# A hybrid mixer and expert trunk: the loop at the front of each layer in another order, and layer 1's residual addition on VectorE

### Which function is being tuned?

```python
m = (sc @ mod_w[i] + mod_b[i])            # modulation rows, 6 x 1024, for latent and context
h = modulate(rms_norm(x, norm1_g[i]), m[:, 0], m[:, 1])
p = h @ w_in[i]
ckv = rms_norm(p[..., KV_OFF:KR_OFF], kv_a_norm_g); kv = einsum('blr,rhe->blhe', ckv, w_ukv)
cq  = rms_norm(p[..., Q_OFF:CONV_OFF], q_a_norm_g); q  = einsum('blr,rhe->blhe', cq, w_uq)
q, k = rms_norm(q, q_norm_g), rms_norm(k, k_norm_g)     # per head, then rotated
...
x = x + m[:, 5] * grouped_moe(h2, ...)    # the previous layer's end: two experts' rows per token
```

### Which lines change?

In the loop of the front, TensorE transposes tile i+1 ahead of the projection of tile i, and takes the modulation slabs of layer 0 in three portions per step instead of one. ScalarE's evacuation is cut in two (queries, keys), and the pieces of ScalarE and VectorE stand in another order. In layer 1 VectorE adds the gated sum to x itself, and Pool no longer does.

```diff
+                def mod_beside(n):
+                    if l == 0:
+                        mod_turns(min(MOD_DONE[0, 0] + n, MOD_DONE[0, TURNS - 1]))
                 rows_up(0)
                 for i in range(AT + 1):
+                    if i + 1 < AT:
+                        rows_up(i + 1)
+                    mod_beside(6 * i + 1)
                     if i < AT:
                         project(i)
+                    mod_beside(6 * i + 3)
                     if i >= 1:
                         latent_T(i - 1)
-                    if i + 1 < AT:
-                        rows_up(i + 1)
-                    if i >= 1:
                         heads_up(i - 1)
-                    if l == 0:
-                        mod_turns(min(MOD_DONE[0, 0] + (6, 16, 21, 26, 32)[min(i, 4)], MOD_DONE[0, TURNS - 1]))
+                    mod_beside(6 * i + 6)
...
                 for i in range(-3, AT + 2):          # ScalarE
+                    if 0 <= i + 1 < AT:
+                        modulated(i + 1)
+                    if 0 <= i - 2 < AT:
+                        head_roots(i - 2)
+                    if 0 <= i + 1 < AT:
+                        modulated_hi(i + 1)
+                    if 0 <= i + 2 < AT:
+                        squares(i + 2)
                     if l and i + 3 < AT:
                         weighted(i + 3)
-                    if 0 <= i + 2 < AT:
-                        squares(i + 2)
-                    if 0 <= i - 2 < AT:
-                        head_roots(i - 2)
-                    if 0 <= i + 2 < AT:
-                        root(i + 2)
                     if 0 <= i - 1 < AT:
                         latent_rows(i - 1)
                     if 0 <= i < AT:
                         latent_squares(i)
-                    if 0 <= i + 1 < AT:
-                        modulated(i + 1)
+                    if 0 <= i - 1 < AT:
+                        queries_out(i - 1)
+                    if 0 <= i + 2 < AT:
+                        root(i + 2)
                     if 0 <= i < AT:
                         latent_roots(i)
-                    if 0 <= i + 1 < AT:
-                        modulated_hi(i + 1)
                     if 0 <= i - 1 < AT:
-                        evacuate(i - 1)
+                        keys_out(i - 1)
...
                     stt(y, yg[t % 2][1], gw[1][:, t:t + 1], y, ALU.mult, ALU.add).then_inc(S("yg_free"), 1)
                     dve.wait_ge(S("yg_free"), at("yg_free", l - 1, t + 1))
-                    tt(y, y, grow[:, v, :], ALU.mult).then_inc(S("y_g"), 1)
+                    link(tt(y, y, grow[:, v, :], ALU.mult))
+                    tt(x_t[:, t, :], x_t[:, t, :], y, ALU.add).then_inc(S("x_new"), 1)
...
                 for i in range(-3, AT + 2):          # VectorE
-                    if l == 0 and i in (2, 5):
-                        mod_rows_out(0, 1 if i == 2 else 2, bank(7))
-                    if l and i + 3 < AT:
-                        summed(i + 3)
+                    if l == 0 and i in (3, 6):
+                        mod_rows_out(0, 1 if i == 3 else 2, bank(7))
                     if 0 <= i - 2 < AT:
                         head_squares(i - 2)
+                        head_norms(i - 2)
+                    if 0 <= i + 1 < AT:
+                        modulated_lo(i + 1)
                     if 0 <= i + 2 < AT:
                         mean_eps(i + 2)
-                    if 0 <= i - 2 < AT:
-                        head_norms(i - 2)
                     if 0 <= i < AT:
                         latent_eps(i)
                     if 0 <= i + 2 < AT:
                         normed(i + 2)
-                    if 0 <= i + 1 < AT:
-                        modulated_lo(i + 1)
                     if 0 <= i < AT:
                         small_norms(i)
+                    if l and i + 3 < AT:
+                        summed(i + 3)
...
                     rotate(t)                        # Pool
-                    if l == 0 and t == LT - 2:
+                    if l == 0 and t == LT - 1:
                         mod_store(0, 2)
...
-                    if l + 1 < DEPTH:
-                        pool.wait_ge(S("y_g"), at("y_g", l, t + 1))
-                        pool.tensor_tensor(x_t[:, t, :], x_t[:, t, :], ytmp[t % 2], ALU.add).then_inc(S("x_new"), 1)
```

More of the change, by code:

```diff
@@ L106, in signals @@
     by_tile = ("cn cnT cn_tr h2T h2_tok h2_tr hT_hi hT_tile h_tok h_tr lg_ps n1_sq n2_sq sgv sv_sq t_gain t_hrt t_qk "
-               "t_sqd t_ss x_new y_w0 yg_free n1_eps n1_rt pj t_sq t_eps t_rt y_g h_aff")
+               "t_sqd t_ss x_new y_w0 yg_free n1_eps n1_rt pj t_sq t_eps t_rt h_aff")
     by_chunk = "cv_cu po_mix po_pl po_pp sgu_mix sgu_sum sgu_u"
@@ L1138, in latent_rows, with queries_out @@
                     act_f(cnT[t % 2][:, 0:n], bank(2 + t % 2)[:, 0:n], ACT.Copy).then_inc(S("cnT"), 1)
-                def evacuate(t):
-                    full = t < NT
+                def queries_out(t):
                     n0 = up_items(l, t)
@@ L1146, in evacuate @@
                         act.wait_ge(S("mod_used"), MOD_DONE[0, TURNS - 1])
-                    if full:
+                    if t < NT:
                         for j in range(2):
@@ L1151, in evacuate, with keys_out @@
                                   bank(6 if j else 2 + t % 2)[:, 0:384].rearrange("p (h e) -> p h e", h=4), ACT.Copy).then_inc(S("up_sb"), 1)
-                        n0 += 2
+                def keys_out(t):
+                    full = t < NT
+                    n0 = up_items(l, t) + (2 if full else 0)
                     for j in range(2):
```

### What did one profiled run look like?

One profiled execution on the slowest core, in us unless ns is written; L12 is line 12 of the kernel. 1 busy time (PEld: TensorE's weight loads), 2 busy tenths in 40 slices (PEclk: granted clock), 3 DMA queues, 4 the chain that ended last, 5 costly groups with the idle time before them and its releaser, 6 DMA issues.

```text
span 2529.2 us, 26918 instructions
## 1 busy us (share of the span) xinstructions
PE 2235.0 (88%) x10633; PEld 1717.2 (68%) x10633; DVE 859.2 (34%) x1102; ACT 681.6 (27%) x1095; POOL 184.9 (7%) x279
## 2 busy tenths in 40 slices
PE   3778999999999999759999937999999999689994
PEld 1335688888888888527777734567787877567773
DVE  1345632232332432340111147553334353411113
ACT  2344531321121222201111146452322222211111
POOL 2110000000000001001010143000000000010101
PEclk6998999999999999878999968899999999889997
DMA  8521011311221313479999960102334243199995
GB/s 281 175 84 42 1 38 42 88 46 46 76 73 46 116 51 134 177 274 340 370 368 364 309 218 30 46 1 80 89 83 120 72 133 108 50 332 368 365 370 199
DMA packets 317406, 392.36 MB, mean 155 GB/s; under 512 B 10960, under 2 KB 271152, under 8 KB 312704
## 3 DMA queue, kind: packets, MB, share of 16 engines
q1 hardware_dynamic: 290560, 297.56, 37.2%
q0 software_dynamic: 14368, 48.37, 5.6%
q10 hardware_dynamic: 12384, 45.09, 4.5%
HBM read 354.21 MB, written 36.77 MB: 155 GB/s over the span
## 4 chain that ended last, share of the span: by engine, by line
PE 59%; DVE 4%; DMA 4%; ACT 3%; issue 2%; POOL 0%; ACTq 0%; SPq 0%; DVEq 0%; POOLq 0%
PE ps L591 23%; PE ps L998 14%; PE ps L1007 7%; PE ps L593 4%; PE ps L990 2%; DMA HTF<-in_mod_w 2%; PE ps L811 2%; PE ps L581 2%; DMA MGZ<-y_rows,slot_i 1%; PE ps L620 1%; PE ps L956 1%; PE ps L770 0%; ACT ps L1110 0%; PE ps L795 0%; DVE WS L1588 0%
## 5 line engine op out<-in xcount | busy, mean ns | idle before, releaser
L591 PE MATMUL ps<-HTH,WS 128*128 128x512 f32 x1664 | 582.1, 398 | 15.8 <-issue 7.3
L591 PEld LDWEIGHTS ps<-HTH,WS 128*128 128x128 f32 x1664 | 315.5, 190 | 91.0 <-issue 9.8
L591 PE MATMUL ps<-HTL,WS 128*128 128x512 f32 x832 | 329.5, 396 | 0.0
L998 PE MATMUL ps<-RING,MGZ 128*128 128x256 f32 x1216 | 276.7, 385 | 2.8 <-ACT MGZ L1400 2.8
L1588 DVE TENSOR_TENSOR WS<-RAWB,WS 128x1024 fp32r<-128x1024 f32 (+1 forms) x128 | 190.6, 1490 | 223.4 <-ACT WS L1210 223.0
L998 PEld LDWEIGHTS ps<-RING,MGZ 128*128 128x128 f32 x1216 | 233.1, 193 | 35.6 <-ACT MGZ L1400 3.9
L1210 ACT ACTIVATE WS<-RAWB 128x1024 fp32r<-128x1024 f32 (+1 forms) x128 | 162.7, 1272 | 271.9 <-PE ps L593 138.3
L593 PE MATMUL ps<-HTH,WS 128*128 128x256 f32 x832 | 233.0, 280 | 0.0
L591 PE MATMUL ps<-BRH,WS 128*128 128x512 f32 x512 | 182.1, 395 | 6.5 <-DVE BRL L1749 3.6
L591 PEld LDWEIGHTS ps<-HTL,WS 128*128 128x128 f32 x832 | 157.8, 190 | 35.9 <-issue 1.0
L1007 PE MATMUL ps<-RING,MGZ 128*128 128x512 f32 x392 | 176.4, 593 | 0.5 <-ACT MGZ L1404 0.5
(11 more groups left out here) (309 smaller groups left out, 3209.8 us busy)
## 6 DMA issues: line engine op xcount, KB each, us to landing
RING<-in_moe_w SPq DMA_DIRECT2D x125, 1024.0 KB, 7.4
RAWB<-in_w_in SPq DMA_DIRECT2D x112, 512.0 KB, 4.0
HTF<-in_moe_w SPq DMA_DIRECT2D x25, 1024.0 KB, 7.3
y_rows<-MGZ ACTq DMA_DIRECT2D x50, 512.0 KB, 6.9
HTF<-in_mod_w SPq DMA_DIRECT2D x24, 1024.0 KB, 8.0
RAWB<-in_w_branch SPq DMA_DIRECT2D x64, 256.0 KB, 4.5
MGZ<-in_mod_w SPq DMA_DIRECT2D x32, 512.0 KB, 4.9
MGZ<-in_mod_w SPq DMA_DIRECT2D x8, 1024.0 KB, 8.9
```

The costliest lines, as they stand in the source:

```text
L591: last = mm(psb(pair)[:, 0:SEQ], a[:, k0 + k, :], b[:, k, 0:SEQ], start=go, stop=end)
L998: last = mm(psb(1)[:, o:o + FF], xgT[j][:, k, :], slot3(s, KD)[:, k, :], start=(k == 0), stop=(k == KD - 1))
```

### How fast was the old version?

| | us |
|---|---|
| median of three runs | 2532.03 (2531.16 to 2537.74) |
| the profiled execution | 2530.93 |
| its span | 2529.2 |
| TensorE busy | 2235.0 (88%) |
| VectorE busy | 859.2 (34%) |
| ScalarE busy | 681.6 (27%) |
| Pool busy | 184.9 (7%) |

### Faster or slower?

Run time stayed within half a per cent, down by 0.34%.

The changed kernel takes 2527.9 us (median of 20 runs, 2517.99 to 2535.24). The kernel before took 2537.55 us in the 20 runs beside it; its three first runs had a median of 2532.03, so the runs are compared by their ratio: 0.9966, 95% interval 0.9954 to 0.9978. Of 2532 us that is 8.6 us less, with an interval of 5.6 to 11.7.

A forecast was written before the change was run, and what follows sets the result against it. The prediction took no single engine as full in the fronts: the in-order loop's last hand-over sets the step. 2532.0 less 8 us in layer 0 and 4 in layer 1 gave 2520 us, range 2510 to 2530.

The forecast's parts named there:

- What bounds the fronts: Both layers' fronts: no engine is full; the tile loop runs in order and the last hand-over sets the step.
- Layer 0's four steps: Layer 0, tile 1's to tile 5's projection: slabs in portions mostly landed, 18 us a step, 75 us against 88.
- Layer 0's two ends: Layer 0: tile 0's projection starts about 3 us later; the later last store of modulation rows may cost 2.
- Layer 0 as a sum: Layer 0's front: what the steps win less what start and late store cost, a gain of 8 us.
- Layer 1's addition: Layer 1: residual addition on VectorE takes some 1.2 us, six times, without the collision that stretched VectorE's sum to 3.74.
- Layer 1's lead: Layer 1: tile 0's projection starts perhaps 2.5 us sooner than 1495.06, the fourth, at 1538.04, some 6.
- Layer 1's tail: End of layer 1's front: VectorE has about 13.5 us of work a step, so part is lost; 4 us remain.
- The rival named: Both layers: early transposes and late sum hold TensorE up 2 us a tile, slabs win nothing; about 2544 us, slower 0.08.
- layer 1's term: Layer 1's front: the gain of 4 us counted in the forecast's sum.

### Why was the prediction right in layer 0 and wrong in layer 1?

A layer's front is the stretch from its loop's first work to the first weight load behind the loop: in layer 0 from the transposes of the modulation row, in layer 1 from VectorE's last copy of the experts' output.

The measured outcome, a kernel 0.34% faster, has one main cause: in layer 0 TensorE takes the 32 modulation slabs 1, 2 and 3 at a time between its other pieces, so that most have landed in the three buffers when it comes to them. Layer 1's part of the change brought nothing, and that is what the forecast missed. With the same order of all else but six slabs in one run, the kernel went from 0.34% faster than before to 0.43% slower, and layer 0's front went from 140.7 to 154.8 us. With only layer 0 changed the kernel was at 0.9978 of before; with only layer 1 changed at 1.0000. The portions in the old order of the engines were not run, so it stays open how much of the gain needs the new order too.

Point by point:

- What bounds the fronts (no engine full, the last hand-over sets the step): right for the fronts as a whole. In a window of 122 us around layer 1's front VectorE, the busiest, works 78.9 us, and shifting one small piece of ScalarE moved the front by 3.9 us.
- Layer 0's four steps, from tile 1's projection to tile 5's, in 75 us instead of 88.1: right, 75.6 measured, with the wait for PSUM bank 7 to be emptied at 2.88 us where 3 were forecast.
- Layer 0's two ends, 3 us lost at the start and perhaps 2 behind: too small in the trace. Tile 0's projection started 5.6 us later and tile 1's 6.0, and the stretch behind tile 5's projection grew by 3.3 us. Most of that growth lies at its front: tile 5's projection took 6.1 us instead of 4.7, slow at its start behind a wait of 2.35 us for a slab, and a slab of 1.0 us now follows it. The last head products add 1.1: they waited 4.75 us for ScalarE and took 5.36, where it was 4.14 and 4.88. That the late store of the modulation rows would cost was the wrong reason: the first weight load did not wait for it but for ScalarE's last evacuation. What did cost was VectorE's later emptying of the bank with these rows (2.77 us), which held the last head squares up by 0.7 us.
- Layer 0 as a sum: near the 8 us forecast. Five traces with the new loop and its portions have a front of 135.9 to 140.7 us, 139.0 on average, and two with the old loop 144.8 and 147.2, 146.0 on average: 7.0 us. On these averages the steps brought 13.8 us and the ends cost 6.8. The timed gain with only layer 0 changed is 5.6 us, with an interval of 2.5 to 8.4.
- Layer 1's addition: its price (1.2 us, measured 1.23) and the end of the collision (the sum at 1.28 us) were right. The collision before, 3.74 us for a sum beside Pool's 2.35, is about the two in succession (1.28 + 2.35 = 3.63). The Trainium skill, page "SBUF — State Buffer", section "Who interferes with whom", says that a VectorE instruction with two SBUF inputs contends with a GpSimd instruction that reads SBUF and that the loser blocks for the whole instruction; the length agrees with that. By the same section of the Trainium skill the one that issues first keeps the ports. The records do not bear that out: the sum is recorded 0.30 us ahead of the addition and yet is the one drawn out, and so is one recorded 0.68 us ahead (4.12 us) in the kernel with only layer 0 changed. But the collision was not what set the front: with the addition on VectorE in the old order, without any collision, layer 1's front took 117.8 us, as with Pool's.
- Layer 1's lead: tile 0's projection 2.5 us sooner, the fourth some 6: right, 2.5 and 5.7 us measured from VectorE's last copy of the experts' output (33.9 against 36.4, and 73.1 against 78.8). The forecast took 1538.04 for the start of the fourth before; that is where the chain of waits enters it, and its first matmul started at 1537.48.
- Layer 1's tail, where part of that lead would be lost and 4 us remain: this step failed. Nothing remained: the front is 118.0 us against 117.9, and over all traces 118.0 to 118.7 in the new order with VectorE adding and 117.1 to 117.9 in the old. Almost all of the lead goes in one step: from the fourth projection to the fifth it is 17.3 us, before it was 12.0. There ScalarE waits for VectorE's head squares (the sums of the heads' squares), which now stand behind sum, gate and addition; behind ScalarE TensorE waits 4.4 us and then runs its head products at half speed (5.26 instead of 2.75 us). The prediction had counted VectorE's work per step (13.5 us; 12.7 and 14.9 us in the two slow steps of some 17), which would have fitted, and not followed the order of hand-overs from VectorE through ScalarE to TensorE. With only ScalarE's head roots (the square roots of these sums) moved behind the copy that TensorE wants, the two waits fell from 4.4 us to 2.6 and 1.0, and the front to 114.1 us. That shows what the order of these two pieces costs, 3.9 us, and not the whole loss: the step from the fourth projection to the fifth still took 17.3 us, now with VectorE busy for 16.7 of them, and the gain came in the step before it and behind the fifth projection. What another order of VectorE's own pieces would give was not run.
- The title of the change, the addition on VectorE, is worth 9.9 us in the new order (with Pool adding, the front took 127.9 us) and nothing in the old one (117.8 with VectorE adding, 117.1 and 117.9 with Pool). It pays back what the new order by itself would have cost: there Pool's addition stands behind two gathers in Pool's queue, and ScalarE, idle for 7.49 us, waits for it where it waited 4.33 us for VectorE's.
- The rival named, TensorE held up at each tile with nothing won from the slabs, some 2544 us: not in the changed kernel. With the six slabs of a step in one run it came close, 2543.2 us, so it was the portions that kept it away.

So the terms were 8 and 4, and the runs gave about 7 and 0; the timed ratio, 8.6 us with an interval of 5.6 to 11.7, fits their sum. That 2527.9 us lies within the stated 2510 to 2530 says nothing for layer 1's term. The absolute time came out above the forecast also because the kernel before ran at 2537.55 us in the runs beside it, not at 2532.03.

That one piece holds up all behind it is the order of the queues: the Trainium skill, page "PSUM — Partial Sum Buffer", section "Engine vs sequencer instructions", calls the queues of ScalarE, VectorE and GpSimd strict FIFO. The traces agree: in the two slow steps ScalarE's roots waited 1.71 and 2.73 us for VectorE, and the copy of the latents behind them waited too, though TensorE's transposes, which it copies, had been done 0.8 and 1.8 us before the roots began. The rest of TensorE's 4.4 us, 3.1 and 2.1 us, is ScalarE's own work between roots and copy (split, squares and, in the first of the two, the next tile's weighting), and then the copy itself.

### What carries over to other kernels?

When weights stream through few buffers beside other work, take at most as many at a time as there are buffers, and put other work between; here that was worth 14 us of a front of 155. When the pieces of several in-order engines are reordered, follow one tile's hand-overs through all queues up to the last tile: a lead of the early tiles is not yet a gain at the end, and a piece that waits should not stand ahead of one that feeds another engine. And try the parts of such a change alone: one that repairs what the other costs looks like a gain only beside it.

### What had not been expected of the hardware

Some waits of TensorE cost twice. Eight head products took 2.82 us behind a wait of 0.67 and 5.26 to 5.47 behind waits of 4.4 us in the changed kernel, and 2.85 behind 2.62 with the head roots moved. Over the two steps up to layer 1's fifth projection the granted clock is 0.99 of full speed with the roots moved and 0.78 in the changed kernel, so part of that stretch ran at 1.2 instead of 2.4 GHz. The length of the last wait alone does not settle it: with only layer 1 changed, eight took 4.51 us behind a wait of 1.97. The Trainium skill, page "TensorE: Matmul & The Clock Gate", section "What's actually happening", gives these two levels and calls the slower the idle one; the durations here, some 5.4 us and 2.8, are in about that ratio.
